# A hybrid encoder layer on eight cores: the second feed-forward's weights requested in rows of 36, 36, 36 and 20

## The edit

The four requests of a unit of the second feed-forward (gate and up, and down) take other rows. Requests 0, 1 and 2 take every third partition of the first 108, 36 rows each; request 3 takes the last 20 partitions. The units of `w_in` and `w_out` keep four requests of 32 rows. Number of requests, bytes, slots, waits and all computation are the same.

```diff
 PARTS, UNDER_WAY = 4, 6
+EVEN_ROWS = 108
 ...
                 for q in range(PARTS):
                     j = REQUEST_OF[r] + q
                     if j >= UNDER_WAY:
                         request_wait(sp, j - UNDER_WAY)
-                    sp.dma_start(slot_of(r)[q:P:PARTS, :], src[q:P:PARTS, :]).then_inc(ring_in[j % UNDER_WAY], 16)
+                    rows = slice(q, P, PARTS)
+                    if r >= R_GU:
+
+                        rows = slice(q, EVEN_ROWS, PARTS - 1) if q < PARTS - 1 else slice(EVEN_ROWS, P)
+                    sp.dma_start(slot_of(r)[rows, :], src[rows, :]).then_inc(ring_in[j % UNDER_WAY], 16)
```

## What the kernel has to compute

```python
x = x + 0.5 * swiglu(rmsnorm(x, ffn1_norm), ffn1_w_gate, ffn1_w_up, ffn1_w_down)
h = rmsnorm(x, mix_norm)
z = h @ w_in                       # projections of the convolution and attention heads
...
x = x + jnp.concatenate([conv_out, attn], axis=-1) @ w_out
x = x + 0.5 * swiglu(rmsnorm(x, ffn2_norm), ffn2_w_gate, ffn2_w_up, ffn2_w_down)
# D_MODEL = 1024, D_FF = 2816; swiglu(x, g, u, d) = (silu(x @ g) * (x @ u)) @ d
```

## Where the time went without the edit

| | |
|---|---|
| Time, median of 3 (lowest to highest) | 549.54 us (545.40 to 551.22) |
| The profiled execution's own time | 544.05 us |
| Its span, slowest core (fastest core) | 542.3 us (536.9) |
| PE busy over the span | 96% |
| Queue q1, share of 16 DMA engines | 55.5% |
| HBM read | 89.44 MB |
| Chain that ended last, DMA `ring<-dn` | 1% |

### One profiled run, no edit

How to read it: one execution, slowest core, us unless ns; L and a number is a source line. 1 busy time by engine, 2 the same in 40 slices (tenths; PEclk the granted TensorE clock), 3 DMA queues, 4 the chain that set the end, 5 groups by cost and what they waited for, 6 DMA issues and landing times.

```text
span 542.3 us, 13545 instructions; the slowest of 8 cores (536.9 to 542.3 us)
## 1 busy us (share of the span) xinstructions
PE 522.6 (96%) x5611; PEld 473.6 (87%) x5611; DVE 381.1 (70%) x694; ACT 214.3 (40%) x433; POOL 42.3 (8%) x54
## 2 busy tenths in 40 slices
PE   8999999999999999999999999999999899898987
PEld 7788999999999999999999998878689588798987
DVE  3879997979799797979889797794499824222200
ACT  5954644544545445445454453552132341100000
POOL 0010000000000000000000000152126710000000
PEclk9999999999999999999999999999999999989899
DMA  8632552443423324343322313999799979988683
GB/s 219 215 116 76 141 137 81 117 118 116 117 82 92 93 86 118 117 118 110 102 82 71 103 40 110 295 304 299 219 300 286 299 253 290 246 264 266 213 289 109
DMA packets 21982, 90.96 MB, mean 168 GB/s; under 512 B 5152, under 2 KB 6048, under 8 KB 15904
## 3 DMA queue, kind: packets, MB, share of 16 engines
q1 hardware_dynamic: 21632, 90.00, 55.5%
q10 hardware_dynamic: 288, 0.09, 0.1%
HBM read 89.44 MB, written 0.62 MB: 166 GB/s over the span
## 4 chain that ended last, share of the span: by engine, by line
PE 83%; DVE 9%; DMA 3%; issue 2%; ACT 1%; SPq 1%
PE ps L993 13%; PE ps L715 11%; PE ps L717 11%; PE ps L716 11%; PE ps L656 11%; PE ps L657 10%; PE ps L658 10%; DVE score L1499 2%; DMA x<-xt 2%; DVE top L1498 2%; PE ps L925 1%; DMA ring<-dn 1%; PE ps L759 1%; DVE xl L1267 1%; DVE rp L1487 1%
## 5 line engine op out<-in xcount | busy, mean ns | idle before, releaser
L715 PE MATMUL ps<-xt_h,wh 128*128 128x256 f32 x288 | 81.4, 283 | 0.6 <-ACT snap L1045 0.6
L717 PE MATMUL ps<-xt_h,wl 128*128 128x256 f32 x288 | 81.6, 283 | 0.0
L716 PE MATMUL ps<-xt_l,wh 128*128 128x256 f32 x288 | 81.5, 283 | 0.0
L656 PE MATMUL ps<-hid,wh 128*128 128x512 f32 x176 | 69.0, 392 | 0.0
L657 PE MATMUL ps<-hid,wh 128*128 128x512 f32 x176 | 68.9, 392 | 0.0
L658 PE MATMUL ps<-hid,wl 128*128 128x512 f32 x176 | 68.5, 389 | 0.0
L717 PE MATMUL ps<-xh,wl 128*128 128x256 f32 x216 | 61.2, 283 | 0.0
L716 PE MATMUL ps<-xl,wh 128*128 128x256 f32 x216 | 61.2, 283 | 0.0
L715 PE MATMUL ps<-xh,wh 128*128 128x256 f32 x216 | 61.2, 283 | 0.0
L715 PEld LDWEIGHTS ps<-xt_h,wh 128*128 128x128 f32 x288 | 55.2, 192 | 2.1 <-issue 0.7
L716 PEld LDWEIGHTS ps<-xt_l,wh 128*128 128x128 f32 x288 | 55.2, 192 | 1.3
(11 more groups left out here) (230 smaller groups left out, 967.2 us busy)
## 6 DMA issues: line engine op xcount, KB each, us to landing
raw<-gu SPq DMA_DIRECT2D x44, 512.0 KB, 4.5
ring<-gu SPq DMA_DIRECT2D x72, 256.0 KB, 5.2
raw_dn<-dn SPq DMA_DIRECT2D x22, 512.0 KB, 5.7
ring<-dn SPq DMA_DIRECT2D x36, 256.0 KB, 4.6
ring<-win SPq DMA_DIRECT2D x28, 256.0 KB, 5.3
ring<-wout SPq DMA_DIRECT2D x16, 256.0 KB, 5.8
x<-xt SPq DMA_DIRECT2D x4, 512.0 KB, 10.1
ring_x<-win SPq DMA_DIRECT2D x8, 256.0 KB, 5.7
```

What stands on the lines that cost most here:

```text
L656: pe.matmul(out, ah, bh, start=first, stop=False)
L715: pe.matmul(out, ah, bh, start=fresh, stop=False, skip_group_check=True)
L716: pe.matmul(out, ah, bl, start=False, stop=False, skip_group_check=True)
L717: mm = pe.matmul(out, al, bh, start=False, stop=last, skip_group_check=True)
```

## Measured

Change in run time: +3.7%.

The changed kernel takes 568.70 us, the median of 4 runs (563.84 to 570.48), beside 548.89 us of the kernel before (545.40 to 551.22). The ratio is 1.037, 95% interval 1.031 to 1.043: slower by some 20 us. The profiled execution took 568.69 us, its slowest core's span is 566.9 us against 542.3.

A forecast was written before the change was run, and what follows sets the result against it. Loads were taken to bound the kernel: 33 units from 398 us end at 540 to 557 us, plus 2.5 us of matmuls and 2.3 us of stores, 545 to 561 us against 542.3. Predicted 555.5 us, range 547 to 571.

The forecast's parts named there:

- The loads bound the supply of weights, at 3.55 us a unit of 1 MiB, against 2.46 us that TensorE needs.: From 400 us on, loads limit: a unit of four requests takes 3.55 us with DMA engines full; TensorE needs 2.46 us.
- The change moves the load from 16 DMA engines evenly to 12 and 10 of them.: Weight requests: 36 rows use 12 engines, 20 use 10; the busiest carries 11 rows a unit in place of 8.
- A row costs its engine 0.39 to 0.44 us, so eleven rows cost 4.3 to 4.8 us a unit.: Weight loads: constant engine time per row makes 33 units from 398 us end at 540 to 557 us.
- I take 4.4 us a unit: 6 us more.: Weight loads: value chosen for the unit time, said to make the kernel 6 us slower.
- If the shared memory is the limit, rows get faster with fewer engines and a unit stays near 3.55 us.: Weight loads, alternative: no loss except about 1 us in the last load; no separate chance given.
- Less loaded engines bring instructions sooner, 546 us.: Strongest opposing case: memory limits, part of TensorE's pauses like the 2.47 us one disappears; 546 us, no separate chance given.

The follow-up runs named there:

- thirds of 96: Changed kernel with 96 rows in the three strided requests (32 each) and 32 adjacent rows in the last: 563.82 us, ratio 1.035 to the kernel before.

## Review

### Why the prediction was right on the direction and wrong on the size

**The cause of the slowdown is which partitions each request writes.** The kernel before writes every fourth of the 128 partitions with each request; the changed one writes 108 partitions in thirds and then the last 20. With requests of the same 32 rows, but written in the new manner (thirds of 96, then the last 32) while memory was read in the old, the kernel took 563.9 us (1.028 times the time before, 1.024 to 1.032), at 235 GB/s. With the old partitions and the new rows of memory it took 546.7 us (0.997, 0.993 to 1.001), at 292 GB/s. The kernel before had 300 GB/s in the same stretch (400 to 440 us), the changed one 238. The split into sides was run with thirds of 96 and not with the change's own rows, but thirds of 96 alone have nearly the change's loss: 563.8 us, 1.035 times the time before, against 1.037.

*The loads bound the supply of weights, at 3.55 us a unit of 1 MiB, against 2.46 us that TensorE needs.* Right for the changed kernel, for the one before only from 400 to 440 us. Over its whole stage a unit took 4.06 us, since the queue waited 15.2 us for TensorE to free slots and TensorE only 1.4 us for loads: the loads had some 17 us to spare (33 units times 0.51 us, an estimate). After the change TensorE waited 20 us for loads by the profile's own labels, and the last request left 24.2 us later, nearly the whole growth of the profiled span. The slower unit (4.7 us) accounts for some 38 us more of loading, of which those 17 were covered; another 2.8 us are a later start.

*The change moves the load from 16 DMA engines evenly to 12 and 10 of them.* Borne out by the busy share, wrong as the cause. The queue's share of the 16 engines, 0.73 to 0.74 over the loading of the last stage's weights, is that of 8 rows a unit on average and 11 on the busiest (128/176 = 0.73), and with requests of 40, 40, 40 and 8 rows it is 0.62 (128/208). But with 32 rows in each request, so that all 16 engines had 8 rows and a share near 1, the new pattern still took 563.8 us (ratio 1.035, 1.031 to 1.040), almost as much as the change with its 1.037. A unit took 4.4 to 4.5 us on the eight cores, in the changed kernel 4.5 to 4.7, and as much again with 13 rows on the busiest engine. So in this pattern the imbalance adds 0.15 us a unit or so, if the slightly different rows (108 and 96 in thirds) don't. What it would cost alone, with partitions spread as before, no run shows.

*A row costs its engine 0.39 to 0.44 us, so eleven rows cost 4.3 to 4.8 us a unit.* This is the step that failed. The unit did take 4.7 us, inside that bracket, and that is a coincidence. A row's engine time is no constant: it was 0.36 us with 10 engines at work, 0.42 us with 12, 0.54 us with 16 in the new pattern. By a constant 0.43 us, the kernel with 13 rows on the busiest engine should have had a span of 594 us; its span was 568.5. The packets in the kept traces show why (8 KiB each, one row; 400 to 440 us, all eight cores). The shortest took 307 to 309 ns in every kernel. In the kernel before, and with old partitions and new rows of memory, the median was 309 ns; in the changed kernel it was 360 to 400 ns, and with thirds of 96 499 to 540 ns. So an engine can carry a row in 0.31 us, and what it took beyond that changed with the partitions written and with how many engines worked at once (309 to 338 ns with requests of 40, 40, 40 and 8 rows). The rate was 225 to 246 GB/s in all the kernels with the new pattern.

*I take 4.4 us a unit: 6 us more.* The sum was mis-sized here: the value lies near the low end of the forecast's own bracket, and no reason was given. Measured were 4.7 us a unit and 20 us more. Two other terms were short too, so that 4.7 us a unit would have given a span of 558 us and not the 566.9 measured. The first request left at 400.8 us, not 398. And the last load, landed at 558.05 us, had 8.9 us behind it and not 4.8, as two units of matmuls were still to do (6.4 us).

*If the shared memory is the limit, rows get faster with fewer engines and a unit stays near 3.55 us.* The first half came true and the second didn't. Rows did get faster with fewer engines in the new pattern (0.54, 0.42 and 0.36 us with 16, 12 and 10), but the common rate itself fell from 300 to about 235 GB/s. The rows read from memory did not make it fall: with the new ones and the old partitions it was 292. The forecast asked how many rows each engine carries and never where they land.

*Less loaded engines bring instructions sooner, 546 us.* The pauses did shrink, the time did not. TensorE's pauses with no shown cause in the second feed-forward were 6.2 to 10.4 us on the eight cores before and 4.1 to 7.3 us after. With requests of 40, 40, 40 and 8 rows they were 1.9 to 5.4 us, and with thirds of 96, where all engines are loaded, 13.1 to 22.5 us. Nothing was won by it, as TensorE then waited for loads instead. That its instructions came sooner stays an assumption.

Why the partitions matter is settled only in part. Four blocks of 32 adjacent partitions, in order, took 567.5 us (1.040, 1.037 to 1.042) at 231 GB/s; the same four blocks with 64 to 95 moved ahead of 32 to 63 took 556.4 us (1.020, 1.017 to 1.023) at 252 GB/s. Only the order differs. The likely reading is that neighbours in time that fall on the same half, 0 to 63 or 64 to 127, stand in each other's way; but the order of reads from memory changed too, and no third order was run. In the changed kernel each request of 36 rows has 21 or 22 rows in the lower half and 14 or 15 in the upper, and the request of 20 lies in the upper alone, where the kernel before has 16 and 16 each time.

The Trainium skill, "SBUF — State Buffer", "Door 1: The DMA port swizzle", says that partitions 0 to 31 and 32 to 63 reach the same 8 of 16 ports and 64 to 127 the other 8, and from its 27.2 GB/s a port an estimate for one half alone is 218 GB/s. The gain from the order of the blocks fits the two sets. The 231 GB/s of the blocks in order lie above that estimate, but with six requests of 32 partitions under way both halves have work at once, and no run loads one half alone.

What stays open: even with the halves in turn 252 GB/s are not 300, and thirds of 96, which reach both halves with three of four requests, are no faster than 246. Whether something finer than the halves counts, or whether every single request has to load both halves evenly, as before, no run separates. A larger window did not help: the changed kernel with eight requests under way in place of six took 564.5 and 568.2 us (1.038, 1.030 to 1.046).

### What to carry to other kernels

When a stage is bound by loads, let every request spread over the whole range of partitions in equal steps (q, q+4, q+8, ...), and where that is impossible try requests in an order that takes the halves in turn (1.020 in place of 1.040 here). Split a suspected transfer into its two sides: writing the new rows while reading the old, and the reverse, named the guilty side in two runs. A DMA share close to 1, or one that fits a count of engines, does not show that the engines are the limit; vary the number of rows an engine carries and see whether the rate follows.

### What the runs showed of the hardware

The issue of a request by SyncE depends on its rows, not on its bytes alone. Median time of one issue of gate and up weights in the changed kernel was 724 ns, where three of four have 36 rows in steps of 3 (the least, for 20 adjacent rows, 289 ns). With 32 rows in steps of 4 the median was 530 ns (the least 468), with thirds of 96, three of four in steps of 3, it was 505 ns, and with 32 adjacent partitions 311 ns. With adjacent partitions the issues are shorter and the kernel is no faster: first thirds of 96, then blocks of 32 in order (min/median/max ns; first and last start, us):

```profile
L592 SPq DMA_DIRECT2D ring<-gu x72: 317/505/1514, 403.0 to 500.5; - x72
```

```profile
L592 SPq DMA_DIRECT2D ring<-gu x72: 310/311/908, 398.8 to 501.7; - x72
```

Requests of 40 rows cost as much to issue as those of 36 (720 ns). With at most 2.5 us of issues in a unit of 4.7 us none of it bounded the loads here.

One row's packet of 8 KiB took a DMA engine 307 to 309 ns at the least in every kernel. From 400 to 440 us, with every fourth partition written, the median was at that value too (309 ns on all eight cores, at 300 GB/s on the profiled one). With four blocks of 32 adjacent partitions it was 566 to 588 ns at 234 GB/s, and with the same blocks and the halves in turn 509 to 533 ns at 249 GB/s. The engines' busy share was near 1 in all three.
